# First transfers of three stages into a kept tile during the stage before, and inverse roots by a GpSimd power

## What was changed

A tile `sh.raw` of three weight blocks is kept over all stages and takes the place of the stages' own raw tiles. At its end each of the first three stages loads into it what the next one needs first: three weight blocks for stages two and three, and for the DeltaNet stage the first decay rows, the first keys and one pair of bounds. The DeltaNet stage then issues its other loads in a new order, and the turning of its first masks moves behind the first matrices. In the RG-LRU stage the first split stands ahead of the small lambda vectors. To make room, two tiles of stage one share memory. Five inverse roots (head norm, two merge norms, the final norm, with the head norm in four pairs) become mean plus epsilon on VectorE and a power of -0.5 on GpSimd.

```diff
+def land_next(e, sh, blocks, landed):
+    for i, block in enumerate(blocks):
+        e.dma_start(sh.raw[:, i], block).then_inc(landed, 16)
+    e.wait_ge(landed, 16 * len(blocks))
...
 # stage 1, SyncE
+            e.wait_ge(sum_mm, 1)
             e.dma_start(halo[:], io["halo"]).then_inc(halo_in, 16)
             e.dma_start(sh.core[:], io["core"]).then_inc(core_in, 16)
+            land_next(e, sh, (io["w_ab"], io["w_in"][BLK_K], io["w_in"][BLK_Q]), sem("a_next_in"))
...
 # stage 2, SyncE, behind its last loads
+            w.all_split(e, len(JOBS))
+            land_next(e, sh, [io["w_in"][b] for b in (BLK_XL, BLK_YL, BLK_MG)], sem("p_next_in"))
...
 # stage 3, SyncE, behind its last loads
+            w.all_split(e, len(JOBS))
+            for half in range(2):
+                for d in range(2):
+                    row = d * HEADS + half
+                    e.dma_start(sh.first_rows[half][...], sh.grow_d[row:row + 1, 0:2 * P]...)
+            e.dma_start(sh.first_keys, sh.k_d[0:2]...[:, :, 0:N_CTX])
+            e.dma_start(sh.first_off, io["off"][:, 2:4])
...
 # stage 4, SyncE, first pair; ScalarE's queue keeps only the first masks
-            e.dma_start(kt[:, 0, :, 0:N_CTX], ...)
-            load_rows(e, 0, 1)
-            load_rows(e, 0, 0)
+                e.dma_start(kt[:, p % 2], two(sh.k_d)).then_inc(keys_in[p % 2], 16)
+                if p == 0:
+                    # off, the other level masks, rows of round 1, strict
...
 # stage 4, VectorE
-            turn_masks(e, 0, 2, turned)          # ahead of the windows
+                if (rnd, half) == (0, 1):
+                    first_masks_turned()         # in first_u
...
 # stage 4, head norm
-                e.activation(ors[:], oss[:], ACT.Ln, bias=sh.eps[:, 0:1], scale=1.0 / P)
-                e.activation(ors[:], ors[:], ACT.Exp, scale=-0.5)
+                e.tensor_scalar(ors[:], oss[:], 1.0 / P, EPS, ALU.mult, ALU.add)             # VectorE
+                e.tensor_tensor(ors[:], ors[:], sh.eps[:, 2:3].broadcast_to([P, 4]), ALU.pow) # GpSimd
...
 # stage 5, two norms of 256 columns, VectorE behind the diagonals, then GpSimd
-                e.activation(rs[:, norm], ps_s[...], ACT.Ln, bias=sh.eps[:, 0:1], scale=1.0 / D)
-                e.activation(rs[:, norm], rs[:, norm], ACT.Exp, scale=-0.5)
+                e.tensor_scalar(rs[:, norm], ps_s[...], 1.0 / D, EPS, ALU.mult, ALU.add)
+                e.tensor_tensor(rs[:, norm], rs[:, norm], sh.eps[:, 2:3].broadcast_to([P, OWN]), ALU.pow)
...
 # stage 5, final norm of one column: add and mean on VectorE, power on GpSimd
-            e.activation(fss[:, 3:4], fss[:, 2:3], ACT.Ln, bias=sh.eps[:, 0:1], scale=1.0 / D)
-            e.activation(fss[:, 3:4], fss[:, 3:4], ACT.Exp, scale=-0.5)
+            e.tensor_scalar(fss[:, 3:4], fss[:, 2:3], 1.0 / D, EPS, ALU.mult, ALU.add)
+                e.tensor_tensor(fss[:, 3:4], fss[:, 3:4], sh.eps[:, 2:3], ALU.pow)
```

More of the change, by code:

```diff
@@ L175, in norm_and_modulate @@
         rs = sb("a_rs", [P, UN])
-        ut = sb("a_ut", [P, 2, UN])
-        halo = sb("a_halo", [P, UN])
+        ut = sq
+        halo = acc
         ps_ss = ctx.enter_context(nc.psum_tensor("a_ps_ss", [P, 4, 512], F32))
@@ L274, in _ @@
             e.memset(sh.eps[:, 1:2], P * EPS).then_inc(eps_ok, 1)
+            e.memset(sh.eps[:, 2:3], -0.5).then_inc(eps_ok, 1)
             for k in range(1, KT):
@@ L312, in high_weight @@
     slot, raw = n % w.slots, n % w.raw_slots
-    e.wait_ge(w.loaded[raw], 16 * (n // w.raw_slots) + 16)
+    wait(e, w.loaded[raw], 16 * (n // w.raw_slots + 1 - w.landed))
     wait(e, mm_ok, products)
@@ L329, with __init__ @@
 class WeightSlots:
-    def __init__(self, nc, sh, ctx, tag, slots, raw_slots, raw=None):
+    def __init__(self, nc, sh, ctx, tag, slots, raw_slots, raw=None, landed=0):
         sb = lambda n, of, d: ctx.enter_context(nc.sbuf_tensor(f"{tag}_{n}", [P, of, KT, P], d))
         sems = lambda n, of: [sh.sem(f"{tag}_w_{n}{i}") for i in range(of)]
-        self.slots, self.raw_slots = slots, raw_slots
+        self.slots, self.raw_slots, self.landed = slots, raw_slots, landed
         self.hi, self.lo = sb("w_hi", slots, F32R), sb("w_lo", slots, F32R)
@@ L343, in load @@
         raw, before = n % self.raw_slots, n - self.raw_slots
+        if before < 0 and self.landed:
+            return
         if before >= 0:
@@ L346, in load, with all_split @@
         e.dma_start(self.raw[:, raw], block).then_inc(self.loaded[raw], 16)
+    def all_split(self, e, jobs):
+        for n in range(jobs - self.raw_slots, jobs):
+            e.wait_ge(self.lo_ok[n % self.slots], n // self.slots + 1)
+def land_next(e, sh, blocks, landed):
+    for i, block in enumerate(blocks):
+        e.dma_start(sh.raw[:, i], block).then_inc(landed, 16)
+    e.wait_ge(landed, 16 * len(blocks))
 def project(nc, sh, io):
@@ L354, in project @@
         sem = sh.sem
-        w = WeightSlots(nc, sh, ctx, "p", 4, 3)
+        w = WeightSlots(nc, sh, ctx, "p", 4, 3, (sh.raw, [sem(f"p_loaded{i}") for i in range(3)]), landed=1)
         AHEAD = w.slots - 1
@@ L919, in rg_lru @@
         sem = sh.sem
-        w = WeightSlots(nc, sh, ctx, "l", 4, 3)
+        w = WeightSlots(nc, sh, ctx, "l", 4, 3, (sh.raw, [sem(f"l_loaded{i}") for i in range(3)]), landed=1)
         W = OWN0 + OWN
@@ L979, in _ @@
                         e.dma_start(wg[half, m % 2, :, half], io["w_gates"][m, b]).then_inc(wg_in[m % 2], 16)
+            w.all_split(e, len(JOBS))
+            first_in = sem("l_first_in")
+            for half in range(2):
+                for d in range(2):
+                    row = d * HEADS + half
+                    e.dma_start(sh.first_rows[half][:, 2 * d:2 * d + 2].rearrange("p c n -> p (c n)"),
+                                sh.grow_d[row:row + 1, 0:2 * P].broadcast_to([P, 2 * P])).then_inc(first_in, 16)
+            e.dma_start(sh.first_keys, sh.k_d[0:2].rearrange("h p n -> p h n")[:, :, 0:N_CTX]).then_inc(first_in, 16)
+            e.dma_start(sh.first_off, io["off"][:, 2:4]).then_inc(first_in, 16)
+            e.wait_ge(first_in, 16 * 6)
         @block.gpsimd
@@ L1024, in _ @@
         def _(e):
+            low_weight(e, w, 0)
             e.tensor_scalar(lam[:, 0], sh.par[:, P_LAM:P_LAM + 16], -1.0, None, ALU.mult).then_inc(lam_v, 1)
@@ L1099, in _ @@
             e.memset(mask[:], 0.0).then_inc(mask_ok, 1)
-            low_weight(e, w, 0)
             for m in range(TURNS):
@@ L1121, in _ @@
         def _(e):
+            high_weight(e, w, 0, mm_ok, 0)
             e.wait_ge(lam_v, 1)
@@ L1186, in high @@
                 high_weight(e, w, n, mm_ok, products_of(n - w.slots))
-            high(0)
             for m in range(TURNS):
@@ L1367, in deltanet @@
         wide = lambda x, n: min(x + 2, n)
-        off_in, masks_in, first_keys, first_off, first_masks = (
-            sem(f"d_{x}") for x in ("off_in", "masks_in", "first_keys", "first_off", "first_masks"))
+        off_in, masks_in, first_masks = (sem(f"d_{x}") for x in ("off_in", "masks_in", "first_masks"))
         keys_in = [sem(f"d_keys_in{i}") for i in range(2)]
@@ L1410, in rows_loaded @@
         def rows_loaded(rnd, half):
-            return 16 * sum(len(rows_of(r, h)) for r in range(rnd + 1) for h in range(2)
+            return 16 * sum(len(rows_of(r, h)) for r in range(1, rnd + 1) for h in range(2)
                             if place_of(r, h) == place_of(rnd, half) and (r < rnd or h >= half))
@@ L1430, in load_pair @@
                 two = lambda x: x[2 * p:2 * p + 2].rearrange("h p n -> p h n")
-                at = 0 if p else N_CTX
-                e.dma_start(kt[:, p % 2, :, at:], two(sh.k_d)[:, :, at:]).then_inc(keys_in[p % 2], 16)
+                e.dma_start(kt[:, p % 2], two(sh.k_d)).then_inc(keys_in[p % 2], 16)
+                if p == 0:
+                    for lo, hi in ((0, 4), (4, 9)):
+                        e.dma_start(off[:, lo:hi], io["off"][:, lo:hi]).then_inc(off_in, 16)
+                    e.dma_start(level_mask[:, 2:], io["level"][:, 2:]).then_inc(masks_in, 16)
+                    load_rows(e, 1, 1)
+                    load_rows(e, 1, 0)
+                    e.dma_start(strict[:], io["strict"]).then_inc(masks_in, 16)
                 for dst, src in ((qt[:, p % 2], sh.q_d), (zs[:, p % 2], sh.z_d), (krow[:, p % 2].rearrange("p h c n -> p h (c n)"), sh.krow_d),
@@ L1435, in load_pair @@
                     e.dma_start(dst, two(src)).then_inc(pair_in[p % 2], 16)
-            e.dma_start(kt[:, 0, :, 0:N_CTX], sh.k_d[0:2].rearrange("h p n -> p h n")[:, :, 0:N_CTX]).then_inc(first_keys, 16)
-            load_rows(e, 0, 1)
-            load_rows(e, 0, 0)
             load_pair(0)
@@ L1442, in _ @@
                 for half in (1, 0):
-                    load_rows(e, rnd, half)
+                    if rnd > 1:
+                        load_rows(e, rnd, half)
                 if own(rnd) and pair(rnd) + 1 < PAIRS:
@@ L1465, in differences @@
             def differences(rnd, half):
```

(70 more changed lines are left out.)

## What the kernel has to compute

```python
u = modulate(rmsnorm(h, g_pre_mix), m_c[0], m_c[1], m_x[0], m_x[1], n_ctx)
q, k, v, z, a, b, xl, yl, mg = split(u @ w_in)
y_dn = gated_deltanet(q, k, v, z, a, b, ...)   # per head: rmsnorm(o, onorm) * silu(z)
y_lru = rg_lru(xl, yl, ...)
g_dn, g_lru = split(sigmoid(mg + b_merge))
mix = (g_dn * (y_dn @ w_branch_dn) + g_lru * (y_lru @ w_branch_lru)) @ w_out
h = h + gate_rows(rmsnorm(mix, g_post_mix), ...)
u = modulate(rmsnorm(h, g_pre_ffn), ...)
f_gate, f_val = split(u @ w_up)
f = gelu(ffn_dwconv(f_gate)) * f_val
h = h + gate_rows(rmsnorm(f @ w_down, g_post_ffn), ...)
# rmsnorm(u) = u * rsqrt(mean(u*u) + 1e-6) * gain
```

## The kernel as it stood

| what | before |
|---|---|
| median of 3 runs | 1626.32 us (1624.51 to 1630.09) |
| profiled execution, its own time | 1625.84 us |
| its span on the slowest core | 1624.0 us |
| spans of the 8 cores | 1610.4 to 1624.0 us |
| busy TensorE, VectorE, ScalarE, GpSimd | 1404.2, 1068.7, 887.5, 190.3 us |
| first issue of stage 2, 3, 4, 5 | 89.05, 455.79, 764.28, 1290.71 us |
| TensorE busy, 764 to 792 us | 1.23 of 28 us, DMA share 0.80, 235 GB/s |
| last product to last transfer issue | 1613.5 to 1620.95 us |

### Profiler output for the unedited kernel

One profiled execution on the slowest core, in us unless ns is written; L12 is line 12 of the kernel. 1 busy time (PEld: TensorE's weight loads), 2 busy tenths in 40 slices (PEclk: granted clock), 3 DMA queues, 4 the chain that ended last, 5 costly groups with the idle time before them and its releaser, 6 DMA issues. The chain is left out here.

```text
span 1624.0 us, 25312 instructions; the slowest of 8 cores (1610.4 to 1624.0 us)
## 1 busy us (share of the span) xinstructions
PE 1404.2 (86%) x9740; PEld 1288.9 (79%) x9740; DVE 1068.7 (66%) x1939; ACT 887.5 (55%) x1498; POOL 190.3 (12%) x256
## 2 busy tenths in 40 slices
PE   2569999999879999971499999999999689699997
PEld 1269999999878888860499989989989588588885
DVE  2627777777744988885367766767756555776664
ACT  4415565555536889984266666666666335622222
POOL 0000000000000000000334333334233100000000
PEclk9879999999979999995599998999989799799999
DMA  8333444444242222201531004014010184077672
GB/s 257 117 109 107 159 159 159 159 160 148 83 155 78 72 83 91 81 17 24 177 101 55 13 14 137 12 29 121 17 48 1 49 301 156 31 236 259 241 250 112
DMA packets 70760, 185.96 MB, mean 115 GB/s; under 512 B 12576, under 2 KB 35760, under 8 KB 67440
## 3 DMA queue, kind: packets, MB, share of 16 engines
q1 hardware_dynamic: 59744, 158.00, 30.3%
q10 hardware_dynamic: 10896, 26.33, 4.5%
HBM read 162.72 MB, written 21.58 MB: 113 GB/s over the span
## 5 line engine op out<-in xcount | busy, mean ns | idle before, releaser
L456 PE MATMUL p_ps_d<-u_hi,p_w_hi 128*128 128x396 f32 (+3 forms) x672 | 209.4, 312 | 32.5 <-DVE p_w_lo L323 32.5
L456 PE MATMUL p_ps_d<-u_hi,p_w_lo 128*128 128x396 f32 (+3 forms) x672 | 207.6, 309 | 0.0
L456 PE MATMUL p_ps_d<-u_lo,p_w_hi 128*128 128x396 f32 (+3 forms) x672 | 206.8, 308 | 0.0
L1731 DVE TENSOR_TENSOR d_xs<-d_ps_x,d_level 128x512 fp32r<-128x512 f32 (+1 forms) x192 | 118.3, 650 | 78.9 <-PE d_ps_x L1573 78.6
L1904 ACT ACTIVATE d_tt<-d_ps_x 128x512 fp32r<-128x512 f32 (+1 forms) x192 | 110.3, 574 | 88.0 <-PE d_ps_x L1585 87.4
L456 PEld LDWEIGHTS p_ps_d<-u_hi,p_w_hi 128*128 128x128 f32 x672 | 127.3, 189 | 32.9 <-DVE p_w_lo L323 32.5
L999 PE MATMUL l_ps_d<-u_hi,l_w_hi 128*128 128x256 f32 (+3 forms) x448 | 141.3, 315 | 11.9 <-DVE l_w_lo L323 11.9
L999 PE MATMUL l_ps_d<-u_hi,l_w_lo 128*128 128x256 f32 (+3 forms) x448 | 135.4, 302 | 0.0
L999 PE MATMUL l_ps_d<-u_lo,l_w_hi 128*128 128x256 f32 (+3 forms) x448 | 134.9, 301 | 0.0
L1585 PE MATMUL d_ps_x<-d_xs,d_ut 128*128 128x256 f32 x720 | 124.0, 293 | 9.7 <-DVE d_xs L1731 9.7
L456 PEld LDWEIGHTS p_ps_d<-u_hi,p_w_lo 128*128 128x128 f32 x672 | 127.6, 190 | 0.2
(11 more groups left out here) (314 smaller groups left out, 3430.3 us busy)
## 6 DMA issues: line engine op xcount, KB each, us to landing
m_raw<-in_w_up SPq DMA_DIRECT2D x43, 512.0 KB, 5.8
p_raw<-in_w_in SPq DMA_DIRECT2D x32, 512.0 KB, 4.5
p_ada_w<-in_w_ada SPq DMA_DIRECT2D x16, 1024.0 KB, 5.9
l_raw<-in_w_in SPq DMA_DIRECT2D x32, 512.0 KB, 3.9
merge_raw<-in_w_up SPq DMA_DIRECT2D x21, 512.0 KB, 5.9
m_raw<-in_w_down SPq DMA_DIRECT2D x20, 512.0 KB, 3.7
a_ada_w<-in_w_ada SPq DMA_DIRECT2D x8, 1024.0 KB, 15.9
d_rbt<-decay_scratch SPq DMA_DIRECT2D x60, 128.0 KB, 4.2
```

The lines of the kernel that those rows point to most:

```text
L456: mm = e.matmul(ps_d[no % 3][:, 0:width], wt[:, slot, k, :], u[:, k, c0:c0 + width], start=(i == 0), stop=(i == 3 * KT - 1))
L1731: e.tensor_tensor(by_two(xs[place_of(rnd, half)], n), by_two(of4(ps_x[place_of(rnd, half)]), n), spread(level_mask[:, s:s + n // 2, l, :]) ...
```

## Expected

Where the change acts, engines were taken to wait for first transfers or ScalarE's tables; 10 + 16.5 + 5.5 + 2.3 - 5 = 29 us, rounded up to 31 for a higher clock, gave 1595 us, range 1585 to 1607.

## On the chip

New time over old: 1.0197, so slower.

The changed kernel takes 1659.22 us (median of 4 runs, 1655.96 to 1659.54); the kernel before takes 1625.63 us beside it. The ratio is 1.0197, 95% interval 1.0174 to 1.022: slower by about 2%, where 1595 us was forecast.

What follows compares the result with a forecast made beforehand.

Steps and rivals of the forecast that it cites:

- the term for the two 256-column norms: Merge stage: power on GpSimd estimated at 3.5 us each, against 2 us saved, 5 us lost together.
- the large case: Merge norms: a 256-column power takes about 22 us on GpSimd, twice on the path, about 1634 us; slower: 0.03.
- Stages two and three gain 10 us by landing their first blocks early: Starts of stages two and three: first loads of 5.0 and 5.1 us both come off, 10 us.
- 16.5 us less at the start of stage four: Stage four, first issue to first inversion product: 28.0 us falls to about 11.5 us, 16.5 us gained.
- 1.5 us for each head norm: Head norm between pairs, without table loads: 1.5 us for each of three, 1 us at the last.
- 2 us for the clock of the whole kernel: Whole kernel: gain of 29 us rounded up to 31 for a higher granted clock after shorter idle.
- About 2.3 us at the end: End chain, from squares to scale: loses two table loads of 1.28 us, about 2.3 us after a short power.

## Looking back

### Why the prediction was wrong

**The main cause.** Two instructions make the kernel slower: the power of -0.5 over 256 columns on GpSimd, once in each norm of the merge stage, takes 41.1 us each, and the other engines wait. With only these two norms back on ScalarE the kernel took 1579.2 us instead of 1659.2, and stage five 328.9 us instead of 406.7 on core 0. With a multiplication in the power's place, on the same engine and of the same shape (it computes no inverse root, and the step before it scales by a smaller number), the instruction took 0.61 us and the kernel 1579.0 us.

**The step that failed** is the term for the two 256-column norms: a power was put at six times the price per column of an ordinary GpSimd operation, 3.5 us for 256 columns, so that both norms together would lose 5 us. It measured 41.1 us, 67 times the price of a multiplication of the same shape, and the term came to 78 us of stage five on core 0 and 80 us of the medians. The forecast said itself that no row priced the power, and gave the large case, 22 us each and 1634 us in all, a chance of 3%; the truth was nearly twice that price. The estimate multiplied a known operation by a guess, though the other side of the term was small: 2 us saved for both norms in the forecast, and with both on ScalarE VectorE waits 5.2 us for them in all. Little could be won there and the loss was open. Without this term the forecast would have been 36 us of gain; the kernel with the two norms back gained 47.

**Stages two and three gain 10 us by landing their first blocks early: right, a little less.** With the kept tile alone, stage three starts 5.2 us earlier on core 0 and then takes 304.4 us instead of 308.5, 9.3 us together; by the medians of the eight cores stage four starts 7.9 us earlier (761.2 to 753.3 us). The first split runs right behind the barrier.

**16.5 us less at the start of stage four: right in mechanism, near in size.** From the first issue to the first inversion product passed 12.1 us in the changed kernel instead of 28.05 on core 0 (forecast: 11.5); the first level masks landed 8 us behind their issue on core 1, not 6. But core 0 was the slowest to start: the median of the eight cores was 24.9 us before and 12.0 with the kept tile alone, 12.9 us less. The stage as a whole gained 14.8 us with the kept tile alone on core 0 and 7.7 by the medians: on six cores the granted clock rose later behind the start (0.58 to 0.64 in the third stretch of 15 us, against 1.00 on the other two), and why is open. All the landing together: 1604.8 us against 1625.9, 21 us.

**1.5 us for each head norm: far too little.** The head norm was worth 24.5 us in the DeltaNet stage of core 0 (511.6 us with the kept tile alone, 487.2 with the head norm's power as well), where 5.5 were forecast. Three changes of pair hold 23.8 of them, 7.9 us each, and all eight cores show this stretch at 323.8 to 327.6 us against 302.0 to 303.0. The forecast counted a direct wait, and 2 us for the clock of the whole kernel. The runs showed two waits of TensorE at each change, 1.56 us behind ScalarE and 1.37 us for the outputs that the norm scales, and a lowered clock behind them. The profile of before, core 0, around the first change (length, busy us of PE, PEld, DVE, ACT and POOL, granted clock, DMA share, GB/s):

```profile
965.00:970.00 5.00, 2.15 (x16) 1.71 (x14) 2.92 (x9) 3.95 (x9) 1.72 (x2) 0.95 0.00 0
970.00:975.00 5.00, 4.85 (x23) 4.85 (x24) 2.36 (x5) 2.44 (x6) 4.27 (x7) 0.50 0.07 12
975.00:980.00 5.00, 5.00 (x26) 5.00 (x25) 2.31 (x4) 1.45 (x4) 0.00 (x0) 0.50 1.00 292
980.00:985.00 5.00, 5.00 (x34) 5.00 (x32) 2.80 (x9) 2.35 (x5) 0.48 (x1) 0.68 0.96 363
```

The other two changes show the same (0.90, 0.50, 0.50, 0.73 and 0.85, 0.50, 0.50, 0.79). In the changed kernel, which has the power here, core 0 stood at 1.00 in every stretch of 30 us from 824 to 1212 us. With the kept tile alone the two stretches of 10 us behind each change were granted 0.57 and 0.75, 0.54 and 0.78, 0.51 and 0.80. The two waits make 2.9 of the 7.9 us, which leaves 5.0 us for the lowered clock; the first pair of stretches lacks 10 x (0.43 + 0.25) = 6.8 us of full clock, and TensorE was busy in 8.56 and 9.21 us of the two. No run held the clock up and kept the waits, so this division is worked out, not measured; that both go when the head norm leaves ScalarE is measured.

The Trainium skill, "TensorE: Matmul & The Clock Gate", section "HAM oscillation — how this bites in real kernels", tells of this kind of loss, there with waits for transfers: a wait lets the clock fall, and the work behind it starts at the low rate. This trace agrees: after a busy stretch at 1.00 two short waits, of 1.56 and 1.37 us, were followed by stretches at 0.50.

**About 2.3 us at the end: right.** With the final norm's power stage five of core 0 took 2.0 us less, and from the second sum of squares to the scale passed 1.0 us instead of 3.5.

**The sum.** The span of core 0 went from 1624.0 us to 1597.5 with the kept tile alone, to 1570.7 with the powers of the head norm and the final norm as well, and to 1648.6 with those of the two merge norms: -26.5, -26.8 and +77.9 us, together +24.6. These are steps of one chain, so they must add up. The medians give -21.0, -25.6 and +80.0. Part of core 0's larger step for the landing is a difference between cores: 2.4 us of it lie in stage five, whose median over the eight cores was 332.0 us before and 332.2 with the kept tile alone.

### What to carry to other kernels

An operation that no row prices must not enter a sum as a multiple of another one: where its possible gain is a few table loads, its worst price decides, and it is to be measured at the size at which it will run. The same GpSimd power was a gain at 1 and 4 columns (0.55 and 1.0 to 1.4 us in place of two table loads on the critical engine) and ruin at 256, so tile width belongs to the choice. And a short wait of TensorE in a stage that otherwise keeps it busy is to be read together with the granted clock of the stretches behind it: there two waits of 2.9 us together came with a loss of 7.9 us.

### What the runs showed of the hardware

- GpSimd's power on float32 costs 0.159 us per column of 128 partitions (worked out from 0.549 us for 1 column and 41.12 us for 256); a multiplication of 256 columns takes 0.61 us. The Trainium skill, "GPSIMD Engine Reference", section 3.1, has an ordinary GpSimd add at 1.96 times VectorE's; the trace here agrees for ordinary operations (128x512: 1.26 to 1.29 us on GpSimd, 0.69 us on VectorE, 1.8 times).
- In the head norm, the two merge norms and the final norm of the kernel before, ScalarE loaded a table for the one and again for the other, 1.283 us each time. The Trainium skill, "ScalarE: Activation LUTs", section "Table sets: the hidden batching unit", has one load for ln and then exp, as one set holds both. The measurement decides: two loads stand in the trace at each of these norms.
- In stage four two waits of TensorE close together, 1.56 and 1.37 us, were followed by some 15 us of lowered clock (0.50, 0.50 and 0.68 in stretches of 5 us), at each of the three changes of pair.
